# Experts of a hybrid decoder step: the scatter of one pair moves ahead of the next pair's w1 products

## What was changed

The scatter of the pair before stands ahead of all eight w1 and w3 units, not behind the first four. It follows `turn_gates` directly.

```diff
                         turn_gates(before, 1 - h)
                     if h == 0:
                         e.wait_ge(xg_read, (r * QUADS + q) * 8 + 8)
-                    hidden(g, buf, h, range(0, 4))
                     if not begin:
                         scatter(before)
-                    hidden(g, buf, h, range(4, 8))
+                    hidden(g, buf, h, range(0, 8))
                     if not begin:
                         e.wait_ge(sc_read, NO * g)
                     if not last:
```

## The program it belongs to

```python
def moe_ffn(h, w_rg, b_rg, w_re, b_re, w1, w3, w2):
    ...
    def run_block(args):
        tok, g, e = args
        xb = h_pad[tok]
        u = jax.nn.silu(xb @ w1[e]) * (xb @ w3[e])
        return (u @ w2[e]) * g[:, None].astype(xb.dtype)

    ys = lax.map(run_block, (buf_tok.reshape(n_blocks, MOE_BLOCK), buf_g.reshape(n_blocks, MOE_BLOCK), blk_e))
    out = jnp.zeros((N + 1, D_MODEL), ys.dtype).at[buf_tok].add(ys.reshape(rows, D_MODEL))[:N]
    return out.reshape(*lead, D_MODEL).astype(h.dtype)
...
    return x + moe_ffn(rmsnorm(x, g_ffn), w_rg, b_rg, w_re, b_re, w1, w3, w2)
```

## The kernel as it stood

| | |
|---|---|
| time, median of 3 runs | 2564.55 us (2561.71 to 2564.72) |
| time of the profiled execution | 2562.71 us |
| its span | 2561.1 us |
| PE busy | 2388.7 us (93%) |
| DVE busy | 692.6 us (27%) |
| ACT busy | 437.1 us (17%) |
| moved over the whole span | 615.16 MB |
| window from 2300 to 2400 us: PE busy, DMA share, GB/s | 99.31 us, 0.99, 410 |

### Profiler output for the unedited kernel

How to read it: one execution, slowest core, us unless ns; L and a number is a source line. 1 busy time by engine, 2 the same in 40 slices (tenths; PEclk the granted TensorE clock), 3 DMA queues, 4 the chain that set the end, 5 groups by cost and what they waited for, 6 DMA issues and landing times. The chain is left out here.

```text
span 2561.1 us, 36161 instructions
## 1 busy us (share of the span) xinstructions
PE 2388.7 (93%) x14736; PEld 1306.9 (51%) x14736; DVE 692.6 (27%) x1295; ACT 437.1 (17%) x901; POOL 127.3 (5%) x181
## 2 busy tenths in 40 slices
PE   7999999999998898887999989999999999999997
PEld 4655675555555476766445654333333333333332
DVE  1052911111311274555311341111111111111113
ACT  1021012233332422221002320000000000000002
POOL 0000002200101002111000000000000000000000
PEclk9999999999999889999999979999999999999999
DMA  5622335576776121011434355999999999999997
GB/s 162 196 81 66 117 123 160 188 267 239 254 275 244 56 99 25 17 27 62 168 132 164 111 206 230 420 400 396 402 402 391 403 403 403 391 403 405 403 420 297
DMA packets 200795, 615.16 MB, mean 240 GB/s; under 512 B 39630, under 2 KB 115213, under 8 KB 149565
## 3 DMA queue, kind: packets, MB, share of 16 engines
q1 hardware_dynamic: 188141, 576.35, 58.6%
q0 software_dynamic: 10272, 35.96, 4.2%
q10 hardware_dynamic: 2224, 0.56, 0.1%
HBM read 600.56 MB, written 15.01 MB: 240 GB/s over the span
## 5 line engine op out<-in xcount | busy, mean ns | idle before, releaser
L364 PE MATMUL bank<-ht,w 128*128 128x320 f32 (+1 forms) x1888 | 565.3, 441 | 3.7 <-PEq L1616 2.6
L364 PEld LDWEIGHTS bank<-ht,w 128*128 128x128 f32 (+1 forms) x1888 | 340.9, 191 | 140.5 <-issue 29.7
L2970 PE MATMUL bank<-wexp,ut 128*64 128x512 f32 x1024 | 223.5, 594 | 11.0 <-ACT ut L2860 10.6
L2914 PE MATMUL bank<-work 128*64 128x512 f32 x1024 | 226.0, 594 | 1.5 <-DVE work L2783 1.5
L2914 PE MATMUL bank<-wexp,work 128*64 128x512 f32 x1024 | 225.0, 592 | 0.0
L2790 DVE TENSOR_TENSOR x<-x,bank 128x512 f32<-128x512 f32 x160 | 110.1, 688 | 371.9 <-PE bank L2927 363.8
L2970 PEld LDWEIGHTS bank<-wexp,ut 128*64 128x64 f32 x1024 | 71.9, 137 | 152.2 <-issue 136.6
L2914 PEld LDWEIGHTS bank<-wexp,work 128*64 128x64 f32 x1024 | 73.7, 137 | 146.0 <-issue 145.7
L2914 PEld LDWEIGHTS bank<-work 128*64 128x64 f32 x1024 | 72.3, 137 | 139.8 <-issue 138.8
L2894 PE MATMUL bank<-oh,fr 128*128 128x256 f32 x512 | 129.4, 396 | 7.4 <-DVE oh L2776 6.0
L1245 PE MATMUL bank<-work,fr 128*128 128x512 f32 x256 | 115.4, 609 | 1.0 <-DMA work<-in_w_out 0.7
(11 more groups left out here) (478 smaller groups left out, 2385.1 us busy)
## 6 DMA issues: line engine op xcount, KB each, us to landing
wexp<-in_w_e SPq DMA_DIRECT2D x256, 1024.0 KB, 11.0
work<-in_w_e SPq DMA_DIRECT2D x128, 1024.0 KB, 13.5
w<-in_w_in SPq DMA_DIRECT2D x29, 2048.0 KB, 8.4
work<-in_cache_k SPq DMA_DIRECT2D x64, 512.0 KB, 5.6
x<-in_cache_v POOLq DMA_DIRECT2D x64, 512.0 KB, 5.7
work<-in_w_out SPq DMA_DIRECT2D x4, 2048.0 KB, 15.5
work<-in_w_out SPq DMA_DIRECT2D x2, 4096.0 KB, 13.3
work<-in_w_cq SPq DMA_DIRECT2D x1, 4096.0 KB, 13.7
```

Of the source, the lines that this page charges most:

```text
L364: ins = e.matmul(self.bank[self.bank_no[n]][:width, 0:TOK], self.w[:, c % 2, k, j:j + width], self.ht[:, k, :], start=(k == 0), stop=(k == ...
L2914: ins = e.matmul(half(bank[u // 4], a_), xg[buf][:, kk, P * h + SLOTS * a_:P * h + SLOTS * a_ + SLOTS], w[u % RING][:, a_, DE * k:DE * k + ...
L2970: ins = e.matmul(half(bank[2 + c], a_), ut[:, f, SLOTS * a_:SLOTS * a_ + SLOTS], w[u % RING][:, a_, CH * c:CH * c + CH], start=(f == 0), s ...
```

## Expected

The prediction took TensorE to bound the experts and the transfer stream to set the end. A wait of 5.7 us over 13 pairs plus 4.0 us in the tail made 9.7 us, giving 2574 us, range 2567 to 2580.

## On the chip

Run time went up by 0.54%.

The changed kernel takes 2574.03 us (median of eight runs, 2569.60 to 2578.93). The kernel before, run eight times beside it, takes 2559.97 us. The ratio is 1.0054, with a 95% interval from 1.0042 to 1.0066: slower by about 14 us.

A forecast was written before the change was run, and what follows sets the result against it.

The forecast's parts named there:

- That TensorE bounds the experts up to the last pairs: In the experts, the chain of waits runs through TensorE's products, passing to a weight transfer only in the last pair.
- The size of the wait: At each pair's start, the scatter waits for ScalarE's gate copy: 0.59 us lost, 0.15 us back, net 0.44 us.
- The rival: Per pair, the copy hides behind the turning, 0.15 us gained in 15 pairs: 2562 us; faster 0.04, within 0.2% 0.13.
- The 0.15 us of a switch: w1 ahead of the full-width scatter takes 13.88 us, w3 with nothing between 13.73; one switch fewer returns 0.15 us.
- By the start of pair 14, 13 of them make 5.7 us: Before pair 14, the net loss of 0.44 us in each of 13 pairs adds up to 5.7 us.
- The tail: In pairs 14 and 15 the transfer stream sets the end; it stands still 4.0 us and ends that much later.
- That VectorE keeps up: With the scatter ahead of w1, VectorE's adds keep up, since four banks buffer them; no time was added.
- The time itself: The whole kernel was forecast at 2574 us, range 2567 to 2580, with chance 0.83 of being slower.

## Afterwards

### Why the prediction was right on the direction, and short in one term

**The main cause.** The change makes the kernel 14 us slower (2574.03 against 2559.97 us, ratio 1.0054, interval 1.0042 to 1.0066), because TensorE now waits at the beginning of a pair for ScalarE's copy of the turned gates, which the w1 products hid before. With that wait alone put into the kernel before, and the scatter left in its place, the kernel took 2575.07 us. With the gates turned and copied early, so that nothing has to be waited for, the scatter ahead of w1 costs nothing in a plain pair: 61.85 us with it ahead or between. By the traces, from the first w1 products to the end, the 13.77 us are 6.8 from the wait itself (13 pairs x 0.525, net of a saved switch of width), 3.3 from a halved clock behind the loop's two returns, and 3.7 from the end of the weight stream. The halved clock was seen in every trace with the wait and in none without; what sets it off stays open.

**That TensorE bounds the experts up to the last pairs** held. Of the kernel before, the list of TensorE's waits has a single 0.4 us for weights; every plain pair took 62.57 us, where the stream needs 12 x 4.99 = 59.9 for a pair's 12 weight units.

**The size of the wait.** The prediction reckoned 0.59 us lost to the copy, less 0.15 us for one switch fewer between half-width and full-width products, 0.44 us net. Measured are 0.525 us net (63.10 - 62.57). The copy takes its 0.44 us as foretold, but TensorE started 0.13 us behind its end, where 0.05 had been assumed; these 0.08 us are the difference. The rival, that the copy hides behind the turning and the change gains a little, needed no wait at all and falls with the 0.60 us of idle time in a plain pair. The 0.15 us of a switch hold in size, but not in place: the prediction saw them in w1 ahead of the switch to the full-width scatter, while w1 took 13.73 us, with the scatter still behind it, as soon as the gates were turned elsewhere. They lie at the entry to w1 from the full-width turning. The Trainium skill says in "TensorEngine Tiling (Array Packing)", section "Key Properties", that changing the tiling mode drains TensorE; the trace agrees in kind, with 13.88 us for the w1 products directly behind the full-width turning and 13.73 for the w3 products, which follow half-width ones.

**The step that failed.** "By the start of pair 14, 13 of them make 5.7 us" took all 13 pairs as alike; it was 10.1 us. Two of the pairs stand behind a return of the loop, where TensorE is idle for 1.83 and 2.08 us already. In the changed kernel 0.61 us of turning follow, and then the new idle time of 0.61 us, and for the next 3.5 us the granted clock was 0.51 and 0.52, the lower of the two levels; these two pairs lost 1.64 us each beyond the 0.525. With the idle time at the return alone (1.85 and 2.09 us in the kernel before, 2.24 to 2.50 with the gates early) the clock stayed at 1.00. With the wait alone in the kernel before, the clock stood at 0.53 for 6.5 us of w1 products, so the place of the scatter isn't needed for it. That the new idle time itself sets it off isn't shown: in that run the clock fell at 1922.70 us at the first return, 0.16 us ahead of the turning and so before the wait, and at the second as the turning ended. The low clock stood behind all six returns in the traces of the three kernels that wait for the copy there, and behind none of the six in the three that do not. The Trainium skill says in "TensorE: Matmul & The Clock Gate", section "What's actually happening", that the clock has two levels, 1.2 and 2.4 GHz, set by how busy the engine was; the windows agree, with 0.51 and 1.00. The prediction looked at a plain pair only and did not ask what stood ahead of it in the two others.

**The tail** held. The prediction let the stream stand still in pair 14 until its first w1 unit is used, 4.0 us behind the time at which it ran dry, and the end move by that. The share of the transfers fell to 0.47 from 2450 to 2455 us, and the tail from pair 13's w2 products on grew by 3.68 us. The pause itself was 2.7 us and not 4.0, and the kernel before had one of 2.1 us too, under pair 13's w2 products, which the changed kernel doesn't have. The transfer that ends this last pause was issued 3.83 us behind the start of those products before (2420.84), and 27.77 us behind it now (2452.00), four units later: 27.77 - 3.83 - 4 x 4.99 = 3.98 us. So the forecast of 4.0 holds for the place of the last pause, not for its length. The last two w2 units now wait for their weights, where only the last one did before (0.42 us); their starts lie 4.98 us apart, one unit's time at 421 GB/s (timeline of the changed kernel, L2969 being the w2 products, idle before in brackets):

```profile
2531.70 7.30 PE L2969 MATMUL bank<-wexp,ut 128*64 128x512 f32 x32 [0.27 <-ACT ut L2860]
2540.34 3.65 PE L2969 MATMUL bank<-wexp,ut 128*64 128x512 f32 x16 [1.35 <-DMA wexp<-in_w_e]
2545.32 3.65 PE L2969 MATMUL bank<-wexp,ut 128*64 128x512 f32 x16 [1.32 <-DMA wexp<-in_w_e]
```

With the old order put back in the last two pairs alone, that stretch took 2.96 us less and the transfers did not pause.

**That VectorE keeps up** with a scatter at the beginning held: four banks cover it, and in a plain pair the scatter takes 7.13 + 1.87 us, as against 7.06 + 1.87 before.

**The time itself.** 2574 us were predicted and 2574.03 measured, but in part by luck: the sum was 9.7 us where the traces have 13.8, and it was added to a median of three runs, 2564.55 us, that lies 4.6 us above the median of eight. Two errors made up for each other.

### What to carry to other kernels

Work that needs a result from another engine should not directly follow the work that feeds that engine: put independent products between them, or make the feeding work earlier, as the early gates did here (8.2 us by the medians, 2551.92 against 2560.10). A short idle stretch can cost more than its length where another stands just ahead of it, as at a loop's return; look at the granted clock there. When an order changes, ask also where the weight stream runs dry, since its last pause before the end sets when the last weights land.

### What was not expected of the hardware

In the changed kernel TensorE's clock fell to half behind two idle stretches of 1.83 and 0.61 us with 0.61 us of work between them, and stayed there for 3.5 us of dense products; single idle stretches of 1.85 to 2.50 us left it at full in six returns of three kernels. But with only that wait added to the kernel before, it fell within the first stretch (2.26 us) at one return and at the end of the turning at the other, and stood low for 6.5 us of products. So the two stretches together don't explain every fall; what decides was not tried.
